# Two merges without meetings, tiles split as they come, and pairs of units taken tile by tile

## The edit

The merges no longer meet, neither ahead nor behind. Ahead, TensorE waits per PSUM bank for that bank's last reader and for the parts it needs (`pe_merge_ready`). Within, each mixed tile goes to `sq` and is split at once, its high part by ScalarE and its low part by VectorE, into places that are free by then. Behind, the output projection takes its first two units together: for each input tile, three passes of unit 0 and three of unit 1 (`pe_first_pair`). The first two units of the normed stages `b.ffn1`, `b.in` and `b.ffn2` are taken in the same way.

```diff
         (self.scratch_n,), _ = place(region + 8 * T * 4, ("rope_scratch", [P, T], F32))
         self.scratch_cmp = self.tmp[:, 2, :]
 
-        (self.ret_hi, self.ret_lo, self.att_hi, self.att_lo), _ = place(
-            region + 12 * T * 4, ("ret_hi", [P, KD, T], F32R), ("ret_lo", [P, KD, T], F32R),
-            ("att_hi", [P, KD, T], F32R), ("att_lo", [P, KD, T], F32R))
-        (self.mixed_a, self.mix_parts), _ = place(region, ("mixed_a", [P, KD, T], F32), ("mix_parts", [P, 2, KD, T], F32R))
+        (mix_hi, self.ret_hi, mix_lo_1, self.ret_lo, self.att_hi, self.att_lo, mix_lo_2), _ = place(
+            region, ("mix_hi_a", [P, KD, T], F32R), ("ret_hi", [P, KD, T], F32R), ("mix_lo_a", [P, 4, T], F32R),
+            ("ret_lo", [P, KD, T], F32R), ("att_hi", [P, KD, T], F32R), ("att_lo", [P, KD, T], F32R),
+            ("mix_lo_a_end", [P, 2, T], F32R))
+        (mix_lo_3,), _ = place(squares + 5 * T * 4, ("mix_lo_a_tmp", [P, 2, T], F32R))
+        self.mix_parts = {"a.merge": ([mix_hi[:, j, :] for j in range(KD)],
+                                      [lo[:, j, :] for lo in (mix_lo_1, mix_lo_2, mix_lo_3) for j in range(lo.shape[1])])}
 
         (self.p2, self.v2), behind = place(region, ("p2", [P, 18, T], F32), ("v2", [P, TB, 8, P + 1], F32))
         (self.prob_b,), end = place(squares, ("prob_b", [P, 2, 5 * T // 2], F32))
...
@@ -216,7 +219,8 @@
         self.slopes = self.p2[:, 17, 0:8]
         (self.da_out,), _ = place(region + 8 * T * 4, ("da_out", [P, 2, 4, T], F32R))
         (self.sb_out,), _ = place(region, ("sb_out", [P, 2, 4, T], F32R))
-        (self.mixed_b,), _ = place(behind, ("mixed_b", [P, KD, T], F32))
+        (mix_b,), _ = place(region + 2 * KD * T * 4, ("mix_b", [P, 2, KD, T], F32R))
+        self.mix_parts["b.merge"] = tuple([mix_b[:, part, j, :] for j in range(KD)] for part in range(2))
         (self.y2,), _ = place(region, ("y_over_region", [P, KD, T], F32))
 
...
+    def pe_first_pair(self, g, ready, parts):
+
+        nc, sem = self.nc, self.sem
+        nc.tensor.wait_ge(sem("unit_lo"), g + 2)
+        for j in range(KD):
+            ready(j)
+            hi, lo = parts(j)
+            for u in range(2):
+                mm = self.three_passes(self.ps[:, u, :], slice(j * P, (j + 1) * P), hi, lo, (g + u) % RING, j == 0,
+                                       j == KD - 1)
+                if j == KD - 1:
+                    mm.then_inc(sem("unit_used"), 1)
+
+    def pe_first_pair_normed(self, n, g):
+        self.pe_first_pair(g, lambda j: self.pe_hs_ready(n, j), lambda j: (self.hs[:, 0, j, :], self.hs[:, 1, j, :]))
 
 
...
@@ -479,14 +494,18 @@
         late = pre in self.LATE
         free = ("gate_scaled", "up_scaled") if late else ("silu", "act_mul")
         first, last = self.plan[pre + ".up"]["unit"], self.plan[pre + ".up"]["n"] - 1
+        if not late:
+            self.pe_first_pair_normed(pre, first)
         for t, u, g in self.units(pre + ".up"):
+            if not late and g < first + 2:
+                continue
             if t > 0:
                 nc.tensor.wait_ge(sem(free[u % 2]), at(free[u % 2], pre, t - 1, u // 2))
             elif in_front:
                 nc.tensor.wait_ge(sem("resid"), at("resid", in_front, 4 + u))
             nc.tensor.wait_ge(sem("unit_lo"), g + 1)
             for j in range(KD):
-                if g == first:
+                if late and g == first:
                     self.pe_hs_ready(pre, j)
                 mm = self.three_passes(self.ps[:, u, :], slice(j * P, (j + 1) * P), self.hs[:, 0, j, :],
                                        self.hs[:, 1, j, :], g % RING, j == 0, j == KD - 1)
...
     def pe_fm_project(self, name, n):
         nc, sem, to, at = self.nc, self.sem, self.to, self.at
         late = n in self.LATE
+        if not late:
+            self.pe_first_pair_normed(n, self.plan[name]["unit"])
         for t, u, g in self.units(name):
+            if not late and t == 0 and u < 2:
+                continue
...
             nc.vector.wait_ge(sem("ret_hi"), at("ret_hi", t, u))
             nc.vector.tensor_tensor(self.ret_lo[:, tile, :], x, self.ret_hi[:, tile, :].bitcast(F32),
-                                    ALU.subtract).then_inc(sem("ret_lo"), to("ret_lo", t, u))
+                                    ALU.subtract)
             nc.vector.wait_ge(sem("att_hi"), at("att_hi", t, u))
             nc.vector.tensor_tensor(self.att_lo[:, tile, :], self.pq[:, tile, :], self.att_hi[:, tile, :].bitcast(F32),
-                                    ALU.subtract)
+                                    ALU.subtract).then_inc(sem("parts_lo"), to("parts_lo", t, u))
...
-    def out_parts(self, name):
-        return (self.mix_parts[:, 0], self.mix_parts[:, 1]) if name[0] == "a" else self.h_parts
+    def pe_merge_ready(self, name, bank):
+
+        nc, sem, at = self.nc, self.sem, self.at
+        if name == "a.merge":
+            nc.tensor.wait_ge(sem("gr_scaled"), at("gr_scaled", 1, bank))
+            if bank == 2:
+                nc.tensor.wait_ge(sem("parts_lo"), at("parts_lo", 1, 3))
+            if bank == 3:
+                nc.tensor.wait_ge(sem("parts_lo"), at("parts_lo", 1, 3))
+        else:
+            nc.tensor.wait_ge(sem("da_exp"), at("da_exp", 3, bank))
+            if bank == 2:
+                nc.tensor.wait_ge(sem("sb_lo"), at("sb_lo", 3))
+            if bank == 3:
+                nc.tensor.wait_ge(sem("da_lo"), at("da_lo", 3))
 
     def pe_merge(self, name, parts, k_n):
         nc, sem, to, at = self.nc, self.sem, self.to, self.at
@@ -2169,16 +2205,19 @@
                 if tile > 0:
                     done = "merge_scaled" if name[0] == "a" else "sigmoid"
                     nc.tensor.wait_ge(sem(done), at(done, name, tile - 1, part))
+                else:
+                    self.pe_merge_ready(name, part)
                 self.pe_fm_tile(g, part, self.h_parts).then_inc(sem("unit_used"), 1)
                 continue
             for z in ((part - 2,) if per_tile == 4 else (0, 1)):
                 if tile > 0:
                     nc.tensor.wait_ge(sem("branch"), at("branch", name, tile - 1, z))
+                else:
+                    self.pe_merge_ready(name, 2 + z)
                 mm = self.pe_fm_tile(g, 2 + z, parts[z], 0 if per_tile == 4 else z * k_n, k_n)
             mm.then_inc(sem("unit_used"), 1)
-        self.meet(nc.tensor)
-
...
                 nc.scalar.activation(self.tmp[:, part, :], self.ps[:, part, :], ACT.Sigmoid).then_inc(
                     sem("sigmoid"), to("sigmoid", name, tile, part))
-        self.meet(nc.scalar)
-        self.act_hs(name, lambda j: mixed[:, j, :], scaled=False, parts=self.out_parts(name))
+            elif part == per_tile - 1:
+                nc.scalar.wait_ge(sem("mixed"), at("mixed", name, tile))
+                nc.scalar.activation(self.mix_parts[name][0][tile], self.sq[:, tile % 2, :], ACT.Copy).then_inc(
+                    sem("tile_hi"), to("tile_hi", name, tile))
...
                     sem("branch"), to("branch", name, tile, z))
             if part == per_tile - 1:
+                mixed = self.sq[:, tile % 2, :]
+                hi, lo = (x[tile] for x in self.mix_parts[name])
                 nc.vector.wait_ge(sem("branch"), at("branch", name, tile, 1))
-                nc.vector.tensor_tensor(mixed[:, tile, :], self.tmp[:, 0, :], self.tmp[:, 1, :], ALU.add).then_inc(
+                nc.vector.tensor_tensor(mixed, self.tmp[:, 0, :], self.tmp[:, 1, :], ALU.add).then_inc(
                     sem("mixed"), to("mixed", name, tile))
-        self.meet(nc.vector)
-        for j in range(0, KD, 2):
-            self.dve_hs_even(name, j, mixed[:, j, :], parts=self.out_parts(name))
-
-    def pool_merge(self, name, mixed):
+                nc.vector.wait_ge(sem("tile_hi"), at("tile_hi", name, tile))
+                nc.vector.tensor_tensor(lo, mixed, hi.bitcast(F32), ALU.subtract).then_inc(
+                    sem("tile_lo"), to("tile_lo", name, tile))
+
+    def pe_project_out(self, name, merge):
+        nc, sem, at = self.nc, self.sem, self.at
+        hi, lo = self.mix_parts[merge]
+        done = "merge_scaled" if merge[0] == "a" else "sigmoid"
+        nc.tensor.wait_ge(sem(done), at(done, merge, KD - 1, 1))
+        self.pe_first_pair(self.plan[name]["unit"],
+                           lambda j: nc.tensor.wait_ge(sem("tile_lo"), at("tile_lo", merge, j)), lambda j: (hi[j], lo[j]))
         for t, u, g in self.units(name):
-            self.pool_split(g + LOOKAHEAD)
-        self.meet(self.nc.gpsimd)
-        self.pool_hs_odd(name, lambda j: mixed[:, j, :], parts=self.out_parts(name))
-
-    def pe_project_out(self, name, ready):
-        nc, sem, at = self.nc, self.sem, self.at
-        for t, u, g in self.units(name):
+            if t == 0 and u < 2:
+                continue
             if t > 0:
                 nc.tensor.wait_ge(sem("resid"), at("resid", name, u))
             nc.tensor.wait_ge(sem("unit_lo"), g + 1)
```

(78 more changed lines are left out.)

## What the kernel has to compute

```python
# block a, first_block
gate_a, gate_r = jnp.split(jax.nn.sigmoid(g_merge), 2, axis=-1)
mixed = gate_a * (a_out @ w_branch_nsa[layer]) + gate_r * (r_out @ w_branch_ret[layer])
x = x + mixed @ w_out[layer]
...
# block b, token_mixer
merged = jax.nn.sigmoid(ga) * (ya @ w_branch_sb) + jax.nn.sigmoid(gd) * (yd @ w_branch_da)
return merged @ w_out
...
# block b, around each sublayer fn: swiglu, token_mixer, swiglu
u = rms_norm(h, norm_pre[l, i]) * (1.0 + scale) + shift
return h + resid_w * gate * rms_norm(fn(u), norm_post[l, i])
```

## The kernel as it stood

| what | value |
|---|---|
| time, median of 3 runs | 2825.37 us (2823.15 to 2825.85) |
| the profiled execution: its time, its span | 2828.53 us, 2827.2 us |
| TensorE busy | 2673.8 us, 95% of the span |
| VectorE, ScalarE, GpSimd busy | 907.0, 933.1, 1292.3 us |
| share of TensorE in the chain that ended last | 88% |
| granted TensorE clock just before b's meeting ahead of the merge (2228 to 2233 us) | 1.00 |
| the same just after it (2233.7 to 2238 us) | 0.60 |
| the same from 1514.2 to 1529 us (start of `b.ffn1`), and from 2444.7 to 2447 us (start of `b.ffn2`) | 1.00, and 0.50 |

### Profiler output for the unedited kernel

How to read it: one execution, slowest core, us unless ns; L and a number is a source line. 1 busy time by engine, 2 the same in 40 slices (tenths; PEclk the granted TensorE clock), 3 DMA queues, 4 the chain that set the end, 5 groups by cost and what they waited for, 6 DMA issues and landing times.

```text
span 2827.2 us, 30329 instructions
## 1 busy us (share of the span) xinstructions
PE 2673.8 (95%) x12126; PEld 2138.6 (76%) x12126; DVE 907.0 (32%) x1508; ACT 933.1 (33%) x1498; POOL 1292.3 (46%) x653
## 2 busy tenths in 40 slices
PE   8999999978999999999999999999977799899998
PEld 7888888755657887888887888877855587788886
DVE  3222111386653113444214554111055323311111
ACT  4223222235554223322223222223275423322221
POOL 4444444546763444444444444444432344444443
PEclk9999999999999999999999999988988899899999
DMA  4233223320002322455332554222300032133331
GB/s 157 95 99 95 90 98 113 99 75 1 1 1 82 96 91 86 142 188 189 118 96 85 189 192 156 90 79 75 97 14 1 30 97 88 54 97 97 93 93 61
DMA packets 87340, 261.51 MB, mean 92 GB/s; under 512 B 10528, under 2 KB 11808, under 8 KB 87200
## 3 DMA queue, kind: packets, MB, share of 16 engines
q1 hardware_dynamic: 83888, 255.46, 27.8%
q10 hardware_dynamic: 3312, 4.12, 0.5%
HBM read 257.44 MB, written 2.10 MB: 92 GB/s over the span
## 4 chain that ended last, share of the span: by engine, by line
PE 88%; DVE 5%; POOL 3%; ACT 2%; issue 1%; DMA 0%; POOLq 0%; DVEq 0%; ACTq 0%; SPq 0%
PE ps L274 78%; POOL prob L1605 2%; PE ps L285 1%; PE ps L1414 1%; PE ps L1734 1%; PE ps L1384 1%; PE ps L973 1%; DVE k_lo L1196 1%; PE ps L1371 1%; PE ps L310 1%; PE ps L891 0%; PE ps L1372 0%; PE ps L1699 0%; POOL prob_d L2025 0%; PE ps L898 0%
## 5 line engine op out<-in xcount | busy, mean ns | idle before, releaser
L261 POOL TENSOR_TENSOR split_ring<-raw_ring,split_ring 128x1024 fp32r<-128x1024 f32 x416 | 1017.1, 2447 | 1211.7 <-ACT split_ring L254 1211.7
L274 PE MATMUL ps<-hs,split_ring 128*128 128x512 f32 x6240 | 1443.4, 392 | 33.0 <-DVE hs L364 9.5
L274 PEld LDWEIGHTS ps<-hs,split_ring 128*128 128x128 f32 x6240 | 1177.3, 189 | 291.0 <-issue 15.9
L254 ACT ACTIVATE split_ring<-raw_ring 128x1024 fp32r<-128x1024 f32 x416 | 437.6, 1053 | 496.0 <-PE ps L274 482.8
L274 PE MATMUL ps<-ffn_act,split_ring 128*128 128x512 f32 x2112 | 495.4, 396 | 0.0
L274 PEld LDWEIGHTS ps<-ffn_act,split_ring 128*128 128x128 f32 x2112 | 397.8, 188 | 97.0
L545 ACT ACTIVATE ffn_act<-tmp 128x512 fp32r<-128x512 f32 x88 | 55.8, 634 | 405.1 <-DVE tmp L583 405.1
L1605 POOL TENSOR_SCALAR prob<-prob,small 128x512 f32<-128x512 f32 (+3 forms) x128 | 141.0, 1118 | 50.6 <-DVE small L1643 50.6
L583 DVE TENSOR_TENSOR tmp<-ps,tmp 128x512 f32<-128x512 f32 x44 | 30.4, 692 | 311.4 <-PE ps L274 311.4
L274 PE MATMUL ps<-split_ring,hs 128*128 128x512 f32 (+1 forms) x480 | 101.9, 373 | 0.0
L274 PEld LDWEIGHTS ps<-split_ring,hs 128*128 128x128 f32 x480 | 85.4, 188 | 15.9 <-issue 1.0
(11 more groups left out here) (317 smaller groups left out, 2512.8 us busy)
## 6 DMA issues: line engine op xcount, KB each, us to landing
raw_ring<-in_wstream SPq DMA_DIRECT2D x380, 512.0 KB, 3.5
ada_w<-in_w_ada SPq DMA_DIRECT2D x96, 256.0 KB, 3.5
raw_ring<-in_wstream SPq DMA_DIRECT2D x32, 384.0 KB, 3.0
sq<-in_w_ada SPq DMA_DIRECT2D x48, 256.0 KB, 3.8
x<-in_x_t SPq DMA_DIRECT2D x4, 512.0 KB, 6.5
decay<-in_decay ACTq DMA_DIRECT2D x8, 256.0 KB, 2.7
out_t<-x SPq DMA_DIRECT2D x8, 256.0 KB, 2.0
raw_ring<-in_wstream SPq DMA_DIRECT2D x4, 304.0 KB, 2.7
```

Source lines behind the costliest of these rows:

```text
L254: nc.scalar.activation(self.split[:, s, 0, :], self.raw[:, s, :], ACT.Copy).then_inc(self.sem("unit_hi"), 1)
L261: nc.gpsimd.tensor_tensor(self.split[:, s, 1, :], self.raw[:, s, :], self.split[:, s, 0, :].bitcast(F32), ALU.subtract).then_inc(self.sem( ...
L274: mm = self.nc.tensor.matmul(out, lhs, rhs, start=first and j == 0, stop=last and j == 2)
```

## Forecast, written ahead of the run

TensorE was taken to bound the kernel, busy for 95% of the span. Savings of 5.9 + 6.0 + 6.4 + 6.3 + 9.4 = 34.0 us, taken as 33, gave 2792 us, range 2787 to 2799.

## Timing with the edit

Faster: a run takes 1.0% less time than it did.

The changed kernel takes 2796.06 us (median of 4 runs, 2794.96 to 2797.04), against 2825.61 us of the kernel before (4 runs, 2823.15 to 2827.47): a ratio of 0.9896, with a 95% interval from 0.9879 to 0.9913. That is 29.5 us less. The forecast was 2792, which is 33.4 us less than the median it started from.

A forecast was written before the change was run, and what follows sets the result against it.

The forecast's parts named there:

- Ahead of the merges: Fronts of both merges: TensorE's idle hole and slow first 48 matmuls go, saving 5.9 us in block a, 6.0 in b.
- Behind the merges: Output projections: early splitting and the pair covering the last tile remove idling and slow matmuls, 6.4 us in a, 6.3 in b.
- First pairs of three normed stages: First two units taken as a pair save 2.7 us each in b.in and b.ffn2, about 4 in b.ffn1: 9.4 us.
- The term for the clock: In the normed stages' first pairs: about 1.4 us added to 11.05 for a half-clock start; b.ffn1's clock taken as 1.00.
- The way to the other side: Inside the merges: each of 16 tiles holds TensorE about 2.2 us, 35 us come back, time 2827 us.
- The four terms at the merges: Savings ahead of and behind the merges of blocks a and b: 5.9, 6.0, 6.4 and 6.3 us.
- the 1 us cut off for small waits: Whole kernel: the summed saving of 34.0 us was taken as 33, since small waits would reappear.

## Review

### Why the prediction was right, and where it missed

The time fell by 29.5 us, to 2796.06; the forecast was 2792 (33.4 less) with a range from 2787 to 2799. The main cause is that TensorE, which bounds the kernel, no longer stands still at the four edges of the two merges, and no longer starts at half clock behind those pauses. The traces give 6.1 and 6.2 us ahead of the merges and 6.1 and 5.2 us behind them, 23.6 of the 28.0 us that the changed places saved. With the two meetings ahead of the merges put back alone, the kernel took 2810.53 us, 14.5 more.

- **Ahead of the merges, forecast 5.9 + 6.0 us: right, sizes too.** The forecast added a hole of some 4.2 us and the slow start of two units, and said that the parts that later banks need arrive in time. Put back alone, the meetings cost 12.2 us in the trace, where the bare holes are 8.5; the granted clock fell from 1.00 to 0.66 behind b's, and 48 matmuls took 12.70 us behind the hole of 4.29 us, against 11.49 with no hole. The Trainium skill says in "TensorE: Matmul & The Clock Gate", under "What's actually happening", that half clock is the default and that activity releases it. The trace with the meetings agrees: TensorE worked without a break behind the hole, and the clock was back at 1.00 from 2226 us on. A run with extra matmuls ahead of `b.in` does not: there TensorE counted as busy from 1880 to 1907 us and the clock stayed at 0.50, so that the clock of a stretch has to be read from its row.
- **Behind the merges, forecast 6.4 + 6.3 us: mechanism right in part, b's size too large.** The holes and the slow first units went. The forecast named the pair of units as the cover for the last tile; it is not needed. With the two units one after the other the kernel took 2796.49 us, since the last tile is split within 2.8 us and the seven tiles ahead of it are 4.9 us of work in one unit alone. The forecast took a matmul to cost 0.230 us wherever its tiles lie. Block a's projection had units of 5.62 us before the change too, so 6.1 us were lost there, which is what came back. Block b's had units of 5.44 us, and 6.7 were lost (3.70 + 28.82 us for 114 matmuls, less 25.8 at that pace); but b's mixed tiles had to leave `hs`, which the merge still reads, each unit then took 5.62 us, and 8 x 0.18 = 1.4 us were given away again: 5.2 measured.
- **First pairs of three normed stages, forecast 9.4 us: the step that failed, 4.3 measured.** The term for the clock was mis-sized. The forecast allowed 1.4 us for a start at half clock in two stages and none in `b.ffn1`, and so put the pairs at 12.4 and 11.1 us. They took 13.3, 14.0 and 13.8, at a clock of 0.50 for the first 4.5 to 6 us. With extra matmuls ahead, the clock was up by the start of the pairs of `b.in` and `b.ffn2`, and from the first split tile they took 12.60 and 12.63 us instead of 14.87 and 14.67, with tiles arriving at the same pace. That kernel was slower as a whole (2807.97 us), since the extra matmuls delayed the tiles. With the units of these stages one after the other the kernel took 2802.45 us, and two units took 16.0 us again in each stage, against 14.2 to 14.9.
- **Why half clock costs more in a pair.** One unit alone waits for its tiles anyway: from the first split tile, two units one after the other took 16.06 us in `b.ffn1` with the clock at 1.00 (the kernel before) and 16.02 with it at 0.50 for the first 4 us (the changed kernel with single units in these stages). The pair has work for every tile, so half clock costs it time.
- **A smaller part of the same miss is there at full clock too.** The forecast counted a pair as 48 matmuls without a wait, 11.05 us. With the extra matmuls ahead and the clock at 1.00, the three pairs ended some 12.6 us after the first split tile, and TensorE can start 0.9 us after it: 11.7 us, 0.6 more than forecast in each stage. In `b.ffn1` some 0.4 of it is the second tile, by an estimate: TensorE took it up 1.82 us after the first (1500.12 to 1501.94), where six matmuls take 1.38. So of the 5.1 us missed about 3 are the clock and about 2 are this.
- **b.ffn1's clock read from one profile.** The trace before showed 1.00 at its start, and the forecast took that as given. The changed kernel's profile showed 0.50 until 4.5 us into the pair, as did the run with the meetings put back; two other runs with the same code at that place showed 1.00 again, and the pair took about 11.7 us in them instead of 13.3. The Trainium skill says in "TensorE: Matmul & The Clock Gate", under "What's actually happening", that the number of matmuls that run at half clock varies between runs of one kernel. These four runs agree: some 1.6 us of the time of this stage came and went with it. What the pairs save is thus not one number; with the clock up it is 3.4 us a stage, and here it was 1.1 to 1.8.
- **The way to the other side** was that the added waits of ScalarE and VectorE inside the merges would hold TensorE for 2.2 us a tile. Between the first and the last tile of each merge the two traces run in step to within 0.1 us, so it cost nothing.

The four terms at the merges and the three pairs were summed at 34.0 us, cut to 33; the places measured give 28.0. The total lay in the range, which allowed for gains from 26.4 to 38.4 us, because the larger terms held; the 1 us cut off for small waits did not cover the miss at the pairs. The medians lie 29.5 apart, within what their interval allows.

### What to carry to other kernels

Where TensorE bounds the kernel, price a meeting of engines as its hole plus the slow restart, and replace it by waits on what each bank and each operand needs; here that was 6 us for a hole of 4.2, and ahead of the merges all but 0.1 us of the hole was other engines finishing work that TensorE did not need yet. Splitting each tile as it comes, in idle time of other engines, made interleaving two units unnecessary behind the merges; interleave only where tiles arrive slower than one unit uses them. An overlap that fills TensorE while its clock is low is worth less than its matmul count at full clock says (here 1.1 to 1.8 us a stage instead of 3.4), and work put in front to raise the clock must not delay what the tiles wait for. Take the end of a group of matmuls from a reader that waits for it: a reader that is busy with other work reads late, and makes the group look longer.

### What the runs showed of the hardware that I had not expected

The matmuls that read their moving operand from `hs` follow each other so that a unit of 24 takes 5.44 us, and those from tiles placed further up in memory (the mixed tiles of both blocks, the branch outputs of block a) 5.62 us, at the same clock of 1.00 and the same shape; 32 bytes more moved that by 0.02 us only. What makes the difference was not found.

With the extra matmuls in front of the pairs, TensorE counted as busy without a break: 4.00 of 4.00 us from 1884 to 1888, with column sums of one column and three wide matmuls in turn, and 5.00 of 5.00 us from 1900 to 1905, at the end of these and the start of the row broadcast. The granted clock was 0.50 in both stretches. A busy share of 100% in this profile was thus no sign that the engine ran at full clock; the row's clock has to be read beside it.
